# Merge-gate products dealt out into the latent attention loop of the second layer

**Profiler page.** The page is one execution under the profiler, slowest core; times in us unless marked ns, Lnnn a source line. Parts: engine busy times, 40 slices in busy tenths (PEclk is TensorE's granted clock), DMA queues, the critical chain, the costliest instruction groups (busy, mean ns, idle before and its releaser), DMA issues.

```text
span 2155.7 us, 31350 instructions
## 1 busy us (share of the span) xinstructions
PE 2087.1 (97%) x11601; PEld 1875.2 (87%) x11601; DVE 1519.0 (70%) x2879; ACT 1022.8 (47%) x1890; POOL 1006.8 (47%) x564
## 2 busy tenths in 40 slices
PE   8998999999999999999999999999999989999998
PEld 8845789999999999999999999999867767876677
DVE  4697558749998767878777888877688844017853
ACT  4366433358888743333333333334456642336632
POOL 2200255554446666665576666573435443430032
PEclk9998899999999999999999999999999999999999
DMA  5200124457778899999899999995312222220021
GB/s 195 69 11 1 50 88 144 163 182 262 253 260 293 323 338 333 332 341 353 318 337 343 344 323 357 326 336 181 108 59 88 73 84 103 94 79 1 1 78 60
DMA packets 142743, 414.10 MB, mean 192 GB/s; under 512 B 13184, under 2 KB 59904, under 8 KB 140800
## 3 DMA queue, kind: packets, MB, share of 16 engines
q1 hardware_dynamic: 105728, 277.86, 37.2%
q0 software_dynamic: 36864, 134.23, 16.7%
HBM read 370.62 MB, written 41.42 MB: 191 GB/s over the span
## 4 chain that ended last, share of the span: by engine, by line
PE 88%; DVE 5%; ACT 4%; issue 2%; DMA 0%; SPq 0%; DVEq 0%; ACTq 0%
PE bank L474 25%; PE bank L475 24%; PE bank L476 24%; PE bank L813 4%; DVE co L1798 2%; PE bank L992 2%; PE bank L1011 1%; PE wide L1011 1%; PE wide L494 1%; PE wide L1001 1%; DVE sidx L2273 0%; PE bank L1024 0%; PE wide L792 0%; DVE tmp L2308 0%; PE wide L501 0%
## 5 line engine op out<-in xcount | busy, mean ns | idle before, releaser
L2490 POOL TENSOR_TENSOR wl<-wraw,wh 128x1024 fp32r<-128x1024 f32 x273 | 685.7, 2515 | 814.3 <-ACT wh L1128 813.7
L474 PE MATMUL bank<-XH,wh 128*128 128x384 f32 (+2 forms) x1680 | 600.4, 357 | 13.9 <-issue 10.2
L475 PE MATMUL bank<-XL,wh 128*128 128x384 f32 (+2 forms) x1680 | 593.1, 353 | 0.0
L476 PE MATMUL bank<-XH,wl 128*128 128x384 f32 (+2 forms) x1680 | 589.2, 351 | 0.0
L1128 ACT CAST wh<-wraw 128x1024 fp32r<-128x1024 f32 x362 | 378.5, 1046 | 210.4 <-PE bank L476 190.4
L474 PEld LDWEIGHTS bank<-XH,wh 128*128 128x128 f32 x1680 | 317.6, 189 | 44.8 <-issue 19.7
L474 PE MATMUL bank<-WTH,wh 128*128 128x384 f32 x1024 | 347.4, 339 | 0.0
L476 PE MATMUL bank<-WTH,wl 128*128 128x384 f32 x1024 | 347.1, 339 | 0.0
L475 PE MATMUL bank<-WTL,wh 128*128 128x384 f32 x1024 | 346.8, 339 | 0.0
L475 PEld LDWEIGHTS bank<-XL,wh 128*128 128x128 f32 x1680 | 317.8, 189 | 23.8 <-issue 2.1
L476 PEld LDWEIGHTS bank<-XH,wl 128*128 128x128 f32 x1680 | 318.6, 190 | 22.1
(11 more groups left out here) (497 smaller groups left out, 3159.0 us busy)
## 6 DMA issues: line engine op xcount, KB each, us to landing
wraw<-in_wstream SPq DMA_DIRECT2D x362, 512.0 KB
g_scratch<-gs SPq DMA_DIRECT2D x12, 2048.0 KB, 7.4
gr<-g_scratch SPq DMA_DIRECT2D x15, 1536.0 KB
a_scratch<-tmp SPq DMA_DIRECT2D x72, 192.0 KB
tmp<-a_scratch SPq DMA_DIRECT2D x46, 192.0 KB
sq<-a_scratch SPq DMA_DIRECT2D x26, 192.0 KB
h<-in_hT SPq DMA_DIRECT2D x8, 264.0 KB, 6.6
fetched<-in_u_rows,diag POOLq DMA_INDIRECT x128
```

What stands on the lines that cost most here:

```text
L474: pe.matmul(o, w1, x1, start=n == 0, stop=False)
L475: pe.matmul(o, w1, x2, start=False, stop=False)
L476: m = pe.matmul(o, w2, x1, start=False, stop=n == len(ks) - 1)
L2490: return pool.tensor_tensor(lo, src, hi.bitcast(F32), ALU.subtract)
```

**Starting point.**

- measured, 3 runs: 2155.19 us median (2154.96 to 2160.63)
- profiled execution: span 2155.7 us
- TensorE matmul busy: 2087.1 us, 97%
- VectorE, ScalarE, GpSimd busy: 1519.0, 1022.8, 1006.8 us
- chain that ended last: TensorE 88%, VectorE 5%, ScalarE 4%, issue 2%

**Reference program.**

```python
def hybrid_layer(x, ...):
    xn = rms_norm(x, norm_g)
    z = xn @ w_in
    q, c_kv, q_idx, k_idx, w_idx, g_attn, x_rnn, g_rnn, merge = split_cols(z)
    ...
    o = sparse_mla_attention(q, c_kv, q_idx, k_idx, w_idx, w_uk, w_uv)   # 16 heads, latent width 128
    y_attn = (o * jax.nn.silu(g_attn)) @ w_attn_proj
    h = rg_lru(causal_depthwise_conv(x_rnn, conv_w, conv_b), ...)
    y_rnn = (h * jax.nn.silu(g_rnn)) @ w_rnn_proj
    gates = jax.nn.sigmoid(merge + b_merge)
    g_a, g_r = gates[..., :D_MODEL], gates[..., D_MODEL:]
    mixed = g_a * y_attn + g_r * y_rnn
    return x + mixed @ w_out

# inside the attention, for each head and block of 128 queries:
q_lat = einsum('bshd,hcd->bshc', q, w_uk) * HEAD_DIM ** -0.5
logits = einsum('bthc,btkc->bthk', q_lat, c_sel) - slope * dist      # top-k keys only, the rest at -inf
o_lat = einsum('bthk,btkc->bthc', softmax(logits), c_sel)
o = einsum('bshc,hcd->bshd', o_lat, w_uv)
```

**Modification.** The merge products `ma` no longer run ahead of the loop. A generator issues them one k-step (three matmuls) per iteration, on one bank of their own; ScalarE evicts a finished one with the bias alone, and the sigmoid is taken later, in the projection stage. The weight stream on ScalarE goes along, one tile per 8 iterations. The latent queries of a pair of heads share one bank now and are made one head at a time, in two iterations. `XH` is read by the merge products until they end, so the gated outputs wait in f32 (`first_gated` and the freed `qT` tiles) and are split behind the loop, the odd ones on VectorE, the even ones on GpSimd.

```diff
@@ -306,6 +306,7 @@
     eP = [sb(G, f"eP{i}", [128, 512]) for i in range(2)]
     ePT = [sb(G, f"ePT{i}", [128, 512]) for i in range(3)]
     emx = [sb(G, f"emx{i}", [128, 4]) for i in range(6)]
+    first_gated = sb(G, "first_gated", [128, 512])
     eP = [sq[0][:, 0:512], sq[1][:, 0:512], eP[0][:, :], eP[1][:, :], rb[:, 0:512],
           diag[:, :, :].rearrange("p j c -> p (j c)")[:, 0:512]]
     G.close()
@@ -313,6 +314,11 @@
     halves = [wide[i // 2][:, 512 * (i % 2):512 * (i % 2) + 512] for i in range(4)]
     end_factor = [wide[1][:, 0:256], wide[0][:, 512:768]]
     gg = st_gg[:, :]
+
+    def gated_of(c):
+
+        return first_gated[:, :] if c == 0 else qT[:, c - 1, :]
+
     ident_psum = wide[1][:, 896:1024]
     ident_first = wide[0][:, 128:256]
     rest_in = wide[0][:, 256:272]
@@ -961,26 +967,45 @@
             product(hgh, hgl, *full(("rnn", m), (rnn_mixed, m)))
 
 
-        for what in ("q", "ga", "ma"):
+        for what in ("q", "ga"):
             for m in range(2 if what == "q" else 0, 8):
                 product(XH, XL, *full((what, m), (late_out, (what, m))))
-                if (what, m) == ("ga", 7):
-                    broadcast("fin", 512, wide[0])
+        broadcast("fin", 512, wide[0])
         for b in range(4):
             take(b)
-        LQ, SB, TB, OB, PAIR = halves[2], banks[0:2], halves[0:2], [halves[3], banks[2]], banks[3]
-
-        def latent_q(pair):
-            if pair == 0:
+        PAIR, SB, TB, OB, MERGE = halves[2], banks[0:2], halves[0:2], [halves[3], banks[2]], banks[3]
+
+        def latent_q(pair, p):
+            hd = 2 * pair + p
+            if hd == 0:
                 pe.wait_ge(*ld_uk.at("uk"))
                 pe.wait_ge(*idx_step.at("ckvn"))
             else:
-                pe.wait_ge(*lat_q.at(2 * pair - 1))
-            if pair > 2:
+                pe.wait_ge(*lat_q.at(hd - 1))
+            if p == 0 and pair > 2:
                 pe.wait_ge(*lat_gated.at(pair - 3))
-            for p, bank in enumerate((LQ, PAIR)):
-                pe.matmul(bank[:, :], uk[64 * p:64 * p + 64, pair, :], q_of(pair)[64 * p:64 * p + 64, :], start=True,
-                          stop=True).then_inc(*lat_mm.tell(("q", 2 * pair + p)))
+            pe.matmul(PAIR[:, :], uk[64 * p:64 * p + 64, pair, :], q_of(pair)[64 * p:64 * p + 64, :], start=True,
+                      stop=True).then_inc(*lat_mm.tell(("q", hd)))
+
+        def merge_products():
+
+            for m in range(8):
+                n = tile[0]
+                tile[0] += 1
+                bank_of["ma", m] = MERGE
+                for k in range(KT):
+                    if k == 0:
+                        pe.wait_ge(*w_hi.at(n))
+                        pe.wait_ge(*low_of(n))
+                        if m:
+                            pe.wait_ge(*late_out.at(("ma", m - 1)))
+                    w1, w2 = (w[n % NSPLIT][:, k * 128:k * 128 + 128] for w in (wh, wl))
+                    pe.matmul(MERGE[:, :], w1, XH[:, k, 0:512], start=k == 0, stop=False)
+                    pe.matmul(MERGE[:, :], w1, XL[:, k, 0:512], start=False, stop=False)
+                    mm = pe.matmul(MERGE[:, :], w2, XH[:, k, 0:512], start=False, stop=k == 7)
+                    if k == 7:
+                        mm.then_inc(*gemm.tell(("ma", m), ("tile", n)))
+                    yield
 
         def scores2(n):
             hd, qt = UNITS2[n]
@@ -1014,35 +1039,39 @@
 
         def out_head(hd):
             b0 = 64 * (hd % 2)
-            if hd % 2 == 0 and hd > 1:
-                pe.wait_ge(*lat_gated.at(hd // 2 - 1))
-            if hd % 2 == 0 and hd < 12:
-                pe.wait_ge(*lat_q.at(hd + 5))
+            if hd % 2 == 0:
+                pe.wait_ge(*lat_q.at(min(hd + 5, 15)))
+                if hd > 1:
+                    pe.wait_ge(*lat_gated.at(hd // 2 - 1))
             if hd == 0:
                 pe.wait_ge(*ld_uv.at("uv"))
             pe.wait_ge(*lat_o.at(hd))
             pe.matmul(PAIR[b0:b0 + 64, :], uv[:, hd, :], tmp[hd % 2][:, 0:512], start=True, stop=True,
                       skip_group_check=True).then_inc(*lat_mm.tell(("o", hd)))
 
+        merging = merge_products()
         pe.wait_ge(*h_added.at("x2", 7))
-        latent_q(0)
+        latent_q(0, 0)
+        next(merging)
+        latent_q(0, 1)
         for n in range(len(UNITS2) + 7):
             if n < len(UNITS2):
                 scores2(n)
             if 0 <= n - 3 < len(UNITS2):
                 turn2(n - 3)
-            if n % 8 == 2 and n < 56:
-                latent_q(n // 8 + 1)
+            if n % 8 in (1, 3) and n < 56:
+                latent_q(n // 8 + 1, n % 8 // 2)
             if 0 <= n - 4 < len(UNITS2):
                 values2(n - 4)
+            next(merging, None)
             if 0 <= n - 6 < len(UNITS2) and UNITS2[n - 6][1] == 3 and UNITS2[n - 6][0] % 2:
                 out_head(UNITS2[n - 6][0] - 1)
                 out_head(UNITS2[n - 6][0])
-        bank_freed.update({0: [(lat_p, 62)], 1: [(lat_p, 63)], 2: [(lat_o, 15)], 3: [(lat_gated, 7)]})
+        bank_freed.update({0: [(lat_p, 62)], 1: [(lat_p, 63)], 2: [(lat_o, 15)], 3: [(late_out, ("ma", 7))]})
 
 
         def og_ready(c):
-            return (x_hi, ("og", c)), (x_lo_pool, ("og", c))
+            return (x_hi, ("og", c)), ((x_lo_pool, x_lo_dve)[c % 2], ("og", c))
 
         for m in range(8):
             product(XH, XL, *full(("ya", m), (mixed_step, ("ya", m))), x_ready=og_ready if m == 0 else None)
@@ -1612,21 +1641,24 @@
             stream()
             act.wait_ge(*gemm.at("ga", m))
             act.activation(ga[:, m, :], bank_of["ga", m][:, :], ACT.Silu).then_inc(*late_out.tell(("ga", m)))
-        for m in range(8):
-            stream()
-            act.wait_ge(*gemm.at("ma", m))
-            act.activation(ma[:, m, :], bank_of["ma", m][:, :], ACT.Sigmoid,
-                           bias=g("b_merge", m)).then_inc(*late_out.tell(("ma", m)))
-
-        def latent_q(pair):
-            act.wait_ge(*lat_mm.at("q", 2 * pair + 1))
+
+        def latent_q(pair, p):
+            act.wait_ge(*lat_mm.at("q", 2 * pair + p))
             if pair > 1:
                 act.wait_ge(*lat_mm.at("s", 8 * pair - 9))
-            for p, bank in enumerate((halves[2], banks[3][:, :])):
-                act.mul(qlr_of(2 * pair + p), bank, 0.125).then_inc(*lat_q.tell(2 * pair + p))
-
-        latent_q(0)
+            act.mul(qlr_of(2 * pair + p), halves[2], 0.125).then_inc(*lat_q.tell(2 * pair + p))
+
+        def merge_in(m):
+
+            act.wait_ge(*gemm.at("ma", m))
+            act.activation(ma[:, m, :], bank_of["ma", m][:, :], ACT.Identity,
+                           bias=g("b_merge", m)).then_inc(*late_out.tell(("ma", m)))
+
+        latent_q(0, 0)
+        latent_q(0, 1)
         for n in range(len(UNITS2) + 7):
+            if n % 8 == 7 and n < len(UNITS2):
+                merge_in(n // 8)
             if 0 <= n - 3 < len(UNITS2):
                 cols = 128 * (UNITS2[n - 3][1] + 1)
                 act.wait_ge(*lat_mm.at("t", n - 3))
@@ -1640,20 +1672,21 @@
                 act.wait_ge(*lat_max.at(n))
                 act.activation(eP[n % 6][:, 0:cols], eP[n % 6][:, 0:cols], ACT.Exp, bias=emx[n % 6][:, 0:1],
                                accum_out=emx[n % 6][:, 1:2]).then_inc(*lat_soft.tell(n))
-                if n % 8 == 2 and n < 56:
-                    latent_q(n // 8 + 1)
+                if n % 8 in (1, 3) and n < 56:
+                    latent_q(n // 8 + 1, n % 8 // 2)
+                if n % 8 == 0:
+                    stream()
             if 0 <= n - 4 < len(UNITS2) and UNITS2[n - 4][1] == 3:
                 hd = UNITS2[n - 4][0]
                 act.wait_ge(*lat_mm.at("v", n - 4))
                 if hd > 1:
                     act.wait_ge(*lat_mm.at("o", hd - 2))
                 act.copy(tmp[hd % 2][:, 0:512], (halves[3], banks[2])[hd % 2][:, :]).then_inc(*lat_o.tell(hd))
-            if 0 <= n - 6 < len(UNITS2) and UNITS2[n - 6][1] == 3 and UNITS2[n - 6][0] % 2:
-                c = UNITS2[n - 6][0] // 2
-                act.wait_ge(*lat_gated.at(c))
-                act.copy(XH[:, c, 0:512], tmp[2][:, 0:512]).then_inc(*x_hi.tell(("og", c)))
-
-
+
+
+        for c in range(8):
+            act.wait_ge(*lat_gated.at(c))
+            act.copy(XH[:, c, 0:512], gated_of(c)).then_inc(*x_hi.tell(("og", c)))
         act.wait_ge(*lat_o.at(14))
         identity("end")
         def mixed_hi(m):
@@ -1662,6 +1695,7 @@
 
         for m in range(8):
             stream()
+            act.activation(ma[:, m, :], ma[:, m, :], ACT.Sigmoid).then_inc(*late_out.tell(("gate", m)))
             if m > 0:
                 mixed_hi(m - 1)
         mixed_hi(7)
@@ -2414,9 +2448,13 @@
                 if c == 0:
                     dve.wait_ge(*late_out.at(("ga", 7)))
                 else:
-                    dve.wait_ge(*x_lo_pool.at("og", c - 1))
```

(16 more changed lines are left out.)

**Outcome.** Run time stayed within half a per cent, up by 0.38%.

| | |
|---|---|
| changed kernel, 6 runs | 2165.15 us median (2163.63 to 2167.94) |
| kernel before, 6 runs, the same chip | 2156.41 us median (2154.96 to 2160.63) |
| ratio | 1.0038, 95% interval 1.0025 to 1.0051: slower by about 8 us |
| profiled execution | span 2166.1 us, before 2155.7 us |

What follows compares the result with a forecast made beforehand. The prediction took TensorE, with short waits, to set the pace in the second layer's attention. Its terms, -14.5 - 3 + 5.3 + 5.5 + 3 + 3, summed to -0.7 us: 2154.5 us forecast, range 2148 to 2162.

Steps and rivals of the forecast that it cites:

- The price of the exposed norm: Ahead of the loop: TensorE now waits for the final norm's eight VectorE multiplications, formerly under merge products; +5.5 us.
- The stops in the loop close: Second layer's attention loop: k-steps fill both TensorE stops of each pair of heads, 1.94 us in 7.5 pairs; -14.5 us.
- Latent queries one head at a time: Attention loop: a pair's two query products, made singly, cost 1.72 us instead of 1.06; 8 x 0.66 = +5.3 us.
- Weight splits of GpSimd and breaks in the weight loading, +3 us: Attention loop: GpSimd's weight splits may hold up normalizations, and weight-loading breaks cost some hundredths per unit; +3 us.
- Gated outputs split behind the loop, +2 to +4 us: First projection product: splits on VectorE and GpSimd will not keep up with a k-step of 0.70 us; say +3 us.
- 3 us less at the start of the loop: About 2 us of the loop's pipeline fill and 1 us for evicting the last merge bank go; -3 us.
- The strongest way to slower: Loop: k-steps lengthen the chain, stops stay at half size (+7 us), other costs paid fully; 2162 us; slower-outcome chance 0.22.

**Why the prediction was wrong.**

The main cause of the outcome: with the merge products gone from their old place, TensorE stood still for 5.7 us while VectorE applied the final norm, and that stop took its clock away too. After it the granted clock was 0.50 for about 13 us, just where the attention loop starts. With the one wait moved to the first transposition the kernel took 0.9983 of the time before; as changed it took 1.0038. With the wait filled by matmuls that nobody uses it took 1.0001. With nothing but such a wait added to the kernel before, ahead of its merge products, that kernel took 1.0031. By the traces the wait costs the changed kernel 5.1 us and the half clock 6.5 us. The Trainium skill, "TensorE: Matmul & The Clock Gate", section "What's actually happening", says that the default state of the engine's clock is the throttled one and that activity releases it; the traces agree as far as they go, with 1.00 before the stop, 0.50 behind it and 1.00 again after some 13 us of work.

- **The price of the exposed norm: the step that failed.** The prediction put it at +5.5 us, the length of the multiplications plus an issue. The length was right (5.37 us of multiplications, a stop of 5.7 us). What was left out is the clock after it, 6.5 us. Every window that I had read from 1860 to 2120 us had a clock of 1.00, and I carried it over to a kernel in which TensorE stops. The trace before did show what a stop costs, 140 us earlier: ahead of 1744.59 us TensorE stood still for 5.48 us, and up to 1748 us the clock was 0.50.
- **The stops in the loop close: right.** Forecast was that the 1.94 us of stops per pair of heads vanish. In the trace after the chain stays on TensorE, and in the last full pair, where no queries are made, 1.87 us were saved (17.73 us against 14.04 + 5.56).
- **Latent queries one head at a time: right way, too small.** Forecast was +0.66 us per pair, from two passes of 0.86 us. With the wait moved, and seven of these products left out, one in each pair but the first, a pair took 19.03 us instead of 20.23, so one costs 1.20 us. Before, two of them together, on separate halves of the rows, cost 1.06 us of the chain, and the value products behind them took 0.86 us instead of 0.67, 1.25 us in all. So a pair pays about 1.2 us more. The Trainium skill, "TensorE: Matmul & The Clock Gate", section "Part 3: Packing small matmuls", says that matmuls on separate row groups run concurrently; the trace agrees, as 1.06 us for two stands beside 1.05 us for one. A pair with queries therefore saves only 0.62 us (20.23 against 15.29 + 5.56).
- **Weight splits of GpSimd and breaks in the weight loading, +3 us: not there.** No row stood behind this term. A pair without queries saved the whole stops less 0.07 us. This miss and the one on the queries mostly cancel: the loop from the first to the last out product gave 5.0 us.
- **Gated outputs split behind the loop, +2 to +4 us: right way.** Measured +1.9 us, just below the range. The forecast leaned on the wrong engine: the subtraction on VectorE took 1.45 us, not the 2.35 us taken from the output stage. About 1 us is the later start of the first projection product, which waited for GpSimd's first subtraction, and the rest its three pauses, at the pace of GpSimd's 1.73 us per subtraction.
- **3 us less at the start of the loop: not seen in full.** With the wait out of the way the first part, freed of merge work, was 1.5 us shorter than before, closed stops included.
- **The sum** was -0.7 us, with a range up to 2162 us; the measured 2165.15 us lies above it by less than the missing clock term. Against the traces the exposed norm was 6.1 us too low (5.5 against 11.6), start and loop without it promised 2.7 us too much (-9.2 against -6.5), and the end was 1.1 us too high. The strongest way to slower named stops that stay open in the loop; they closed, and it became slower by another way.

The profiled sum is +7.0 us (10.1 - 5.0 + 1.9), the measured ratio means +8.2 us with an interval from 5.4 to 11.0.

**What to carry to other kernels.**

When work moves away from TensorE, look at what ran under it on the other engines: it is now exposed, and the stop can cost more than its length (here 5.1 us of wait and 6.5 us of half clock behind it). Look in the trace at hand for a stop of like length, and read the granted clock behind it. Place a wait ahead of the first instruction that truly needs it; here that one line turned 0.4% slower into 0.2% faster. Here two small matmuls on separate halves of the rows cost as much as one (1.06 and 1.05 us), so splitting such a pair pays the price of one more each time.

**What the runs showed of the hardware that was not expected.**

The half clock did not last equally long behind like stops. With the wait alone in the kernel before, and behind that kernel's own stop of 5.48 us at 1744.59 us, TensorE ran dense 128-row products with 512 columns, and the clock was back at 1.00 within about 4 us. In the changed kernel it ran latent queries on 64 rows, single k-steps and small scores in turn, records back to back too, and the clock stayed at 0.50 from 1892 to 1904 us and read 0.85 from 1904 to 1908. The same mixed work ran at 1.00 throughout where the clock had not fallen: from 1888 to 1900 us with the wait moved, and from 1887 to 1899 us with the wait filled. Which property of that work kept the clock down was not tried.

A latent query product of two passes took 1.05 us of the chain at full clock where a score product with as many columns took 0.86, and left about 0.2 us more in the products behind it (value products of four blocks took 1.09 us right after a query and 0.89 elsewhere).
